# Splitting weights behind the softmax maxima in the second block's attention

### Which function is being tuned?

```python
h = rmsnorm_2(x, attn_norm_g[l]) * (1.0 + sc1) + sh1
proj = jnp.einsum('bsd,df->bsf', h, w_in[l])
o_a = swa_sink_attention(q_a, k_a, v_a, swa_sinks[l], rel_bias)
c_q = rmsnorm_2(proj[..., OFF_MLA_CQ:OFF_MLA_CKV], mla_q_norm_g[l])
c_kv = rmsnorm_2(proj[..., OFF_MLA_CKV:OFF_MLA_KR], mla_kv_norm_g[l])
k_rope = rope(proj[..., OFF_MLA_KR:IN_COLS], positions)
q_b = jnp.einsum('bsr,rf->bsf', c_q, w_uq[l])
kv_b = jnp.einsum('bsr,rf->bsf', c_kv, w_ukv[l])
o_b = mla_attention(q_nope, q_rope, k_nope, k_rope, v_b)
mix = jnp.concatenate([o_a, o_b], axis=-1)
x = x + g1 * jnp.einsum('bsm,md->bsd', mix, w_out[l])
```

### Which lines change?

While the attention of the second block runs, the plan sets a lag of two parts, then one, for the low parts. With a lag set, `split` puts only the high part of the next part into the list and, once more than that many low parts are owed, the oldest low part; and the first softmax step of a head pair (the maxima) is followed by one owed low part. After the first two slabs of the output projection the lag is set to none and the owed low parts are put.

```diff
     run(sl_ka)
     st["rate"] = 0.8
+    assert not products
+    st["lag"] = 2
     attention(16, 0, 8, True, "h5")
     run(*sl_qa[2:4])
+    st["lag"] = 1
     run(sl_cq)
     run(sl_ckv)
     flush("h5")
...
     run(*ukv)
     st["rate"] = 1.5
     attention(16, 8, 12, True, "h5", 8)
+    st["lag"] = 1
     run(out2[0], out2[1])
+    st["lag"] = 0
+    while st["lo"] < st["split"]:
+        low()
     run(out2[2], out2[3])
```

### Where does the old version spend its time?

One profiled execution on the slowest core, in us unless ns is written; L12 is line 12 of the kernel. 1 busy time (PEld: TensorE's weight loads), 2 busy tenths in 40 slices (PEclk: granted clock), 3 DMA queues, 4 the chain that ended last, 5 costly groups with the idle time before them and its releaser, 6 DMA issues.

```text
span 2097.3 us, 29342 instructions
## 1 busy us (share of the span) xinstructions
PE 2083.6 (99%) x11460; PEld 1792.0 (85%) x11460; DVE 1508.3 (72%) x1998; ACT 1058.3 (50%) x1529; POOL 21.8 (1%) x41
## 2 busy tenths in 40 slices
PE   9999999999999999999999999999999999999998
PEld 8888888888888888888888887888888888888887
DVE  6869676889889888898766766587555565556555
ACT  6655555554444334444456666565433444344443
POOL 0000000000000000000000000000000000000000
PEclk9999999999999999999999999999999999999999
DMA  8787334889889999889765525465555555555543
GB/s 335 276 311 274 109 131 171 302 310 337 324 314 337 370 370 359 328 337 337 297 255 188 197 77 201 171 231 184 198 192 190 193 188 197 187 197 182 200 183 120
DMA packets 74968, 506.40 MB, mean 241 GB/s; under 512 B 8730, under 2 KB 9226, under 8 KB 16976
## 3 DMA queue, kind: packets, MB, share of 16 engines
q1 hardware_dynamic: 70992, 488.67, 63.4%
q0 software_dynamic: 3120, 15.07, 2.0%
q10 hardware_dynamic: 720, 0.79, 0.1%
HBM read 501.79 MB, written 2.18 MB: 240 GB/s over the span
## 4 chain that ended last, share of the span: by engine, by line
PE 95%; DVE 2%; ACT 1%; issue 0%; DMA 0%; SPq 0%; DVEq 0%; ACTq 0%
PE region L1181 40%; PE region L1115 30%; PE region L1119 16%; PE region L1170 2%; PE bank L1278 1%; PE region L1171 1%; PE bank L1227 1%; PE bank L1237 1%; PE bank L1154 1%; DVE m_WLO L1948 1%; PE bank L1291 1%; ACT m_WHI L1561 1%; ACT m_SP L1641 0%; PE bank L1206 0%; DMA m_RAW<-in_nsa_w_in 0%
## 5 line engine op out<-in xcount | busy, mean ns | idle before, releaser
L1948 DVE TENSOR_TENSOR m_WLO<-m_RAW,m_WHI 128x1024 fp32r<-128x1024 f32 (+3 forms) x729 | 867.0, 1204 | 448.5 <-ACT m_WHI L1561 415.2
L1561 ACT ACTIVATE m_WHI<-m_RAW 128x1024 fp32r<-128x1024 f32 (+3 forms) x729 | 751.4, 1042 | 660.2 <-PE region L1181 305.2
L1181 PE MATMUL region<-m_WHI,m_HL 128*128 128x512 f32 x1152 | 359.9, 394 | 0.2 <-issue 0.2
L1115 PE MATMUL region<-m_HL,m_WHI 128*128 128x512 f32 x1472 | 357.4, 393 | 0.0
L1115 PE MATMUL region<-m_H,m_WHI 128*128 128x512 f32 x1376 | 328.7, 391 | 0.0
L1115 PEld LDWEIGHTS region<-m_HL,m_WHI 128*128 128x128 f32 x1472 | 269.5, 188 | 52.0 <-issue 0.3
L1115 PEld LDWEIGHTS region<-m_H,m_WHI 128*128 128x128 f32 x1376 | 252.9, 188 | 48.8
L1181 PEld LDWEIGHTS region<-m_WHI,m_HL 128*128 128x128 f32 x1152 | 212.9, 188 | 43.9 <-issue 1.3
L1984 DVE CUSTOM_DVE_ANT_0 m_RAW<-m_RAW,m_CROW,m_consts 128x2048 f32<-128x2048 f32 x96 | 225.1, 2345 | 0.0
L1181 PE MATMUL region<-m_WLO,m_HL 128*128 128x512 f32 x576 | 224.6, 390 | 0.0
L1181 PE MATMUL region<-m_WHI,m_HIDL 128*128 128x512 f32 (+1 forms) x512 | 198.3, 387 | 0.0
(11 more groups left out here) (338 smaller groups left out, 1734.2 us busy)
## 6 DMA issues: line engine op xcount, KB each, us to landing
m_RAW<-in_w_ff SPq DMA_DIRECT2D x124, 1024.0 KB, 4.8
m_RAW<-in_w_mod SPq DMA_DIRECT2D x96, 1024.0 KB, 6.6
m_RAW<-in_ffn_w_in SPq DMA_DIRECT2D x88, 1024.0 KB, 6.5
m_RAW<-in_ffn_w_out SPq DMA_DIRECT2D x44, 1024.0 KB, 6.9
m_RAW<-in_nsa_w_in SPq DMA_DIRECT2D x36, 1024.0 KB, 5.6
m_RAW<-in_nsa_w_out SPq DMA_DIRECT2D x16, 1024.0 KB, 5.0
m_RAW<-in_w_out SPq DMA_DIRECT2D x16, 1024.0 KB, 5.0
m_RAW<-in_w_first SPq DMA_DIRECT2D x8, 1024.0 KB, 6.5
```

The lines of the kernel that those rows point to most:

```text
L1115: mm = e.matmul(region[s["reg"]][:, b, :], hi[:, i, c:c + 128], both[:, k + a + i, :, :].rearrange("p a s -> p (a s)"), start=k + a + i == ...
L1181: mm = e.matmul(o, lhs, rhs, start=start and i == 0, stop=fin and i == 2, skip_group_check=True)
L1561: e.activation(WHI[u % 4][:, 0:(z - a) * ncol], raw[:, a * ncol:z * ncol], ACT.Copy).then_inc(a_hi, 1)
L1948: e.tensor_tensor(WLO[u % 4][:, 0:m], raw[:, a * ncol:z * ncol], WHI[u % 4][:, 0:m].bitcast(F32), ALU.subtract).then_inc(v_lo, 1)
```

### What were the times without the change?

| what | value |
|---|---|
| median of 3 runs | 2098.69 us |
| lowest and highest | 2098.38 and 2100.43 us |
| profiled execution, own time | 2099.12 us |
| its span | 2097.3 us |
| TensorE (PE) busy | 2083.6 us (99%) |
| VectorE (DVE) busy | 1508.3 us (72%) |
| ScalarE (ACT) busy | 1058.3 us (50%) |
| granted clock of TensorE | 0.999 |

### What was expected?

The prediction took TensorE to bound the kernel where the change acts, with 2.5 us idle about all that could be won. It summed 2098.7 - 1.5 = 2097.2 us, range 2094.4 to 2099.8.

### What happened to the run time?

Run time stayed within half a per cent, up by 0.19%.

The kernel after takes 2102.65 us (median of 18 runs, 2100.67 to 2106.18), the kernel before 2098.69 us (median of 18 runs). The ratio is 1.0019, 95% interval 1.0013 to 1.0026: slower by some 4 us. The profiled execution of after took 2101.86 us, 0.8 us under its median, with a span of 2100.1 us, which is 2.8 us more than the span before.

The account below looks back on a forecast made before the run.

Parts of the forecast that it names:

- a gain of 1.5 us: Second block's attention to first half of output projection: some 1.5 us of TensorE's 1.9 us of named waits come back.
- the band of 0.2%: Whole kernel: a time within 0.2% of the kernel before, given a chance of 0.84.
- the four weight buffers keep enough lead: Weight parts: later low parts would not hold TensorE's matmuls, as the splits run up to four parts ahead.
- the strongest way to the slower side: Twelve head pairs: late low parts hold TensorE 0.4 us each, losing 4.8 us, to 2103.5 us; slower by over 0.2%: 0.05.
- the three waits that were to shrink: TensorE's waits for rotary query (0.8 us), around turned probabilities (0.7) and for evacuated keys (0.4), shortened by an earlier VectorE.
- the four stretches: Four 20 us stretches of the changed region where TensorE idles 2.5 us in all, about all that can be won.
- VectorE's standing for high parts: VectorE waited 18 times, 26.6 us, for ScalarE's high parts; claimed to cost little itself, since TensorE hardly ever waited for VectorE.

### Why was the prediction wrong?

The prediction was 2097.2 us, from a gain of 1.5 us; the kernel took 2102.65 us, some 4 us more than before. That the ratio of 1.0019 still lies in the band of 0.2% to which the prediction gave 0.84 is no merit of its mechanism: a loss came in place of the gain, near the band's slower edge.

**The main cause.** The low part of the second part of a query slab was put, on VectorE, behind the first head pair's normalising, an evacuation and the second pair's maxima. The first of these waits for ScalarE's exponentials. TensorE has the products with just this low part as its next work, so it waited 2.8 us, once; and behind the wait its granted clock was 0.50 for about 3 us. With this low part taken where VectorE stood waiting for the exponentials, and the lag kept, the kernel took 2097.60 us.

**The sum.** The wait is 2.8 us in the trace. With the wait filled by products that nothing reads, and unchanged in length, the time fell by 2.0 us: that is the lower clock's price by the medians. Against them stands the gain of the lag later on: 2098.63 - 2097.78 = 0.85 us, by the run in which the last two query slabs had no lag and all that follows had it. 2.8 + 2.0 - 0.85 = 3.95 us, and 3.96 us were measured. That these agree so closely is luck, as the interval of the ratio, 1.0013 to 1.0026, is some 2.7 to 5.5 us. The single profiled executions give a smaller sum, 2.8 us of waiting, 1.3 us for the clock and 0.8 us less idle time later, 3.3 us in all. Their own times bear that sum out: the same products of the query slabs started at 1180.39 us before and at 1179.84 us after, and the span ended 2.8 us later, so that 3.3 to 3.4 us were lost in between.

**The step that failed** is the one that put the slower side away: "the four weight buffers keep enough lead, as the splits run up to four parts ahead". With the lag that lead is the high parts' alone. Counted in the list of steps, low parts stood two or three parts ahead of the products here before the change, and only one or none after it. That was too little where VectorE went 6.2 us from the end of one low part to the start of the next: TensorE was through with the products ahead of it at 1192.28 us, and the low part was there at 1195.05 us. Before the change this low part was started at 1187.10 us, 5.6 us ahead of TensorE's need at about 1192.7 us (half of the sixteen low products that start at 1191.61 us and take 2.18 us).

**The form of the loss was wrong, too.** A loss of 0.4 us at each of twelve head pairs, 4.8 us, was named as the strongest way to the slower side, and slower by over 0.2% was given a chance of 0.05. The direction of that way was right and its size near, but the size by luck: the loss comes once, between the first head pair and the second, and no other pair showed a wait for a low part. With the lag in the last two query slabs only, the kernel took 2102.53 us, the whole loss. A price for the lower clock behind the wait (0.50 for about 3 us) stood nowhere in the sum; at 1.3 us by the profiled executions and 2.0 us by the medians it is about as large as the whole predicted gain of 1.5 us.

**The gain** was mis-sized. Of the three waits that were to shrink, two did: for the rotary query from 0.8 to 0.2 us, and for the evacuated keys from 0.4 us to nothing. That around the turned probabilities went from 0.7 to 0.9 us. Together they fell from 1.9 to 1.1 us, and a wait for high parts, which grew from 0.4 to 0.7 us, took 0.3 us of that back. The idle time of the four stretches in which they lie fell by 0.8 us. By the medians, 0.85 us (lag off in the two query slabs) and 1.0 us (the one low part taken earlier) were measured against the kernel before. The intervals of those two ratios, 0.9987 to 1.0005 and 0.9986 to 1.0003, hold 1, so that a gain over the kernel before is likely (ten of the eleven runs with the low part taken earlier, 2097.07 to 2097.91 us, lie under the lowest of 33 runs of before, 2098.01 us) but not shown by them.

**What held:** VectorE's standing for high parts, 26.6 us before and 8.6 us after, was worth nearly nothing in itself, at most the 1.0 us above. It wasn't won as free time either. All of VectorE's waits in the stretch of the change add up to 41.0 us before and 44.2 us after: it stood for exponentials and scores in place of high parts.

### What carries over to other kernels?

When work that a full engine needs is moved back in another engine's order, look at the longest stretch that now lies ahead of it there, above all at one that itself waits for a third engine; the mean lead in buffers says nothing about that. Put the work into the gap where the other engine stands waiting, ahead of the step that waits: here that took the whole loss away. And ask what a single wait on TensorE costs beyond its length: here 2.8 us of waiting cost 4.1 us by the profiled executions and 4.8 us by the medians, as the clock was 0.50 for about 3 us behind it.

### What did the runs show of the hardware?

The times also spread more where the clock fell (2100.88 to 2104.93 us with the lag in the query slabs only) than where the wait was filled (2100.00 to 2101.68 us). With the lag in the query slabs only, the four fastest of the eleven runs, up to 2102.40 us, had a mean granted clock of 0.999, and the other seven had 0.998; all runs with the wait filled had 0.999. So the price of the lower clock seems to differ from run to run, and this may be why the medians give 2.0 us and the profiled executions 1.3 us. It is not shown: in the changed kernel one run with 0.999 took 2103.08 us.
